# Padding the four slots of the split weights by 128 bytes each

**Trace summary.** One profiled execution on the slowest core, in us unless ns is written; L12 is line 12 of the kernel. 1 busy time (PEld: TensorE's weight loads), 2 busy tenths in 40 slices (PEclk: granted clock), 3 DMA queues, 4 the chain that ended last, 5 costly groups with the idle time before them and its releaser, 6 DMA issues.

```text
span 2650.7 us, 49016 instructions
## 1 busy us (share of the span) xinstructions
PE 2583.1 (97%) x17558; PEld 2540.4 (96%) x17558; DVE 1587.8 (60%) x2440; ACT 1179.2 (44%) x2007; POOL 176.3 (7%) x179
## 2 busy tenths in 40 slices
PE   8999799999999999999999999999999999999996
PEld 8999699999999999999998889999999999999996
DVE  7999867754533444455567876885544335444555
ACT  6887644543422334343344554554433223343333
POOL 3777000000000000000000000000000000000000
PEclk9999899999999999999999999999999999999998
DMA  8444344444444344445443223444445434444542
GB/s 277 143 136 135 97 144 143 141 144 155 163 153 146 130 154 144 152 167 165 146 153 105 87 72 125 157 140 157 144 154 172 147 129 145 154 143 154 174 143 81
DMA packets 119681, 382.52 MB, mean 144 GB/s; under 512 B 29985, under 2 KB 30369, under 8 KB 119329
## 3 DMA queue, kind: packets, MB, share of 16 engines
q1 hardware_dynamic: 99936, 373.20, 42.3%
q0 software_dynamic: 992, 6.25, 0.7%
q10 hardware_dynamic: 18688, 2.21, 0.6%
HBM read 375.32 MB, written 8.27 MB: 145 GB/s over the span
## 4 chain that ended last, share of the span: by engine, by line
PE 83%; DVE 9%; issue 5%; ACT 2%; DMA 1%; DVEq 1%; POOL 0%; ACTq 0%; SPq 0%; POOLq 0%
PE acc L393 27%; PE acc L395 26%; PE acc L394 26%; DVE w_lo L1155 2%; DVE sc L1346 2%; DMA w_raw<-in_w_in 1%; ACT w_hi L742 0%; POOL prods L341 0%; DVEq L1345 0%; PE acc L419 0%; PE sc L585 0%; PE acc L420 0%; PE acc L421 0%; DVE xr L1390 0%; DVE u_pad L1323 0%
## 5 line engine op out<-in xcount | busy, mean ns | idle before, releaser
L393 PE MATMUL acc<-xh,w_hi 128*128 128x320 f32 (+1 forms) x3648 | 1133.5, 311 | 9.7 <-DVE w_lo L1155 5.7
L395 PE MATMUL acc<-xh,w_lo 128*128 128x320 f32 (+1 forms) x3648 | 1131.3, 310 | 0.0
L394 PE MATMUL acc<-xl,w_hi 128*128 128x320 f32 (+1 forms) x3648 | 1126.8, 309 | 0.0
L742 ACT CAST w_hi<-w_raw 128x1024 fp32r<-128x1024 f32 (+2 forms) x680 | 704.8, 1072 | 520.4 <-PE acc L395 503.4
L1155 DVE TENSOR_TENSOR w_lo<-w_raw,w_hi 128x1024 fp32r<-128x1024 f32 (+2 forms) x680 | 835.5, 1268 | 158.0 <-ACT w_hi L742 158.0
L393 PEld LDWEIGHTS acc<-xh,w_hi 128*128 128x128 f32 x3648 | 686.9, 188 | 23.9 <-DVE w_lo L1155 12.2
L395 PEld LDWEIGHTS acc<-xh,w_lo 128*128 128x128 f32 x3648 | 688.6, 189 | 0.0
L394 PEld LDWEIGHTS acc<-xl,w_hi 128*128 128x128 f32 x3648 | 686.7, 188 | 0.5
L393 PE MATMUL acc<-h_split,w_hi 128*128 128x320 f32 x1408 | 435.3, 309 | 0.0
L394 PE MATMUL acc<-h_split,w_hi 128*128 128x320 f32 x1408 | 434.4, 309 | 0.0
L395 PE MATMUL acc<-h_split,w_lo 128*128 128x320 f32 x1408 | 434.4, 308 | 0.0
(11 more groups left out here) (221 smaller groups left out, 1833.2 us busy)
## 6 DMA issues: line engine op xcount, KB each, us to landing
w_raw<-in_up SPq DMA_DIRECT2D x352, 512.0 KB, 4.2
w_raw<-in_down SPq DMA_DIRECT2D x128, 704.0 KB, 4.8
w_raw<-in_w_in SPq DMA_DIRECT2D x64, 512.0 KB, 5.4
w_raw<-in_w_out SPq DMA_DIRECT2D x32, 512.0 KB, 4.4
w_raw<-in_w_q SPq DMA_DIRECT2D x32, 512.0 KB, 4.4
w_raw<-in_w_o SPq DMA_DIRECT2D x64, 256.0 KB, 2.8
w_raw<-in_w_kv SPq DMA_DIRECT2D x8, 512.0 KB, 4.1
out_y<-xr SPq DMA_DIRECT2D x4, 640.0 KB, 2.9
```

Of the source, the lines that this page charges most:

```text
L393: pe.matmul(out, wh, hi[:, k, 0:width], start=first, stop=False)
L394: pe.matmul(out, wh, lo[:, k, 0:width], start=False, stop=False)
L395: mm = pe.matmul(out, wl, hi[:, k, 0:width], start=False, stop=last)
L742: act.copy(w_hi[:, slot, 0:n], w_raw[:, slot, 0:n]).then_inc(hi_ready, 1)
```

**Old kernel.**

| what | value |
|---|---|
| time, median of 3 runs | 2651.91 us (2651.78 to 2653.94) |
| span of the profiled execution (no time of its own outside the profile is recorded) | 2650.7 us |
| TensorE matmul busy | 2583.1 us (97%), 17558 instructions |
| VectorE busy | 1587.8 us (60%) |
| ScalarE busy | 1179.2 us (44%) |
| mean granted TensorE clock | 0.992 of full speed |
| weights read from HBM | 375.32 MB in all, 145 GB/s over the span |

**Computes.**

```python
for l in range(DEPTH):                       # DEPTH = 2
    if l < N_A_LAYERS:                       # layer 0: gated convolution
        mix, st = conformer_conv(x, conv_a_prev[l], a_w_in[l], ..., a_w_out[l], a_b_out[l])
    else:                                    # layer 1: windowed attention on shared K and V
        q = (x @ b_w_q[j]).reshape(n, t, N_HEADS, HEAD_DIM)
        mix = sink_window_attention(q, k_ext, v_ext, key_valid, b_sinks[j]) @ b_w_o[j]
    x = layer_norm(DN_ALPHA * x + mix, ln_mix_g[l], ln_mix_b[l])
    f, st = conv_ffn(x, ffn_prev[l], f_w_up[l], f_w_dw[l], f_b_dw[l], f_w_down[l])
    x = layer_norm(DN_ALPHA * x + f, ln_ffn_g[l], ln_ffn_b[l])
    if l == N_A_LAYERS - 1:
        kv = (x @ w_kv).reshape(n, t, 2, N_KV_HEADS, HEAD_DIM)
        ...
```

**Change tried.** Each of the four slots of `w_hi` and of `w_lo` is made 32 elements (128 bytes) longer. A slot of 1408 elements is 5632 bytes, which is 11 times 512, so that all slots began at the same place modulo 512 bytes; a slot of 1440 elements is 5760 bytes, so that slots 0 to 3 begin 0, 128, 256 and 384 bytes further on. The pad isn't written or read. `w_raw` is as it was.

```diff
         CHUNK = HALF // 2 * P
         w_raw = sb("w_raw", [P, 4, CHUNK])
-        w_hi = sb("w_hi", [P, 4, CHUNK], F32R)
-        w_lo = sb("w_lo", [P, 4, CHUNK], F32R)
+        SLOT = CHUNK + 32
+        w_hi = sb("w_hi", [P, 4, SLOT], F32R)
+        w_lo = sb("w_lo", [P, 4, SLOT], F32R)
         params = sb("params", [P, n_params])
```

**Forecast.** The prediction took TensorE to bound the kernel, through the matmuls reading `w_hi` and `w_lo`. It summed 16,704 matmuls times no change and about nothing for the splits to 2652 us, range 2645 to 2658 us.

**Outcome.** About level: a run takes 0.34% more time than it did.

The kernel after the change takes 2662.35 us (median of 6 runs, 2658.75 to 2663.43) against 2652.41 us before (6 runs, 2651.27 to 2653.94). The ratio is 1.0034 with a 95% interval of 1.0024 to 1.0044: about 10 us slower, outside the range that was predicted.

What follows compares the result with a forecast made beforehand.

Steps and rivals of the forecast that it cites:

- It can act in one way alone: Whole kernel: only a weight tile's place modulo 512 bytes could matter, for how fast it is loaded, written or read.
- The pitch is the same. That speaks against a pitch set by collisions of addresses: First up and down stretches, 48 matmuls each: 146.5 and 146.7 ns despite unlike activation steps and traffic; expected to stay.
- the first term of its sum: All 16,704 matmuls that read the weight slots: no change in pitch.
- The splits: Copy into `w_hi`, subtraction into `w_lo`, 1072 and 1268 ns: 5% would move the chain 2.7 us; less expected.
- The strongest way to the other side: Tiles straddling 512-byte borders load slower: 12,528 matmuls at 1 ns, 12.5 us, 2664 us; slower by over 0.2% given 0.12.

**Why the prediction was wrong.**

**The main cause.** The change moves two of the four weight slots by 128 bytes modulo 256 relative to the activations. With that the matmuls of the four up stages (the products with the feed-forward up weights) that read the activations `xh` and `xl` follow each other every 147.6 ns instead of 146.4. That is 8.8 of the 10.6 us by which the profiled execution grew; the 2.0 us of the stages that are neither up nor down are not clear of scatter. Three runs show that the relative place is what counts. With all weights moved by 128 bytes and no slot padded the kernel took 2660.5 us. With the weights left in place and the activations moved down by 128 bytes (both modulo 512) it took 2661.0 us, and each matmul position of the second up stage had the same distance to the next as in that run, to 0.6 ns. With slots at different places that are multiples of 256 bytes apart it took 2653.2 us, and no matmul position of that stage changed by more than 0.1 ns.

**"It can act in one way alone": right in kind.** The prediction said that only the place of a tile could matter, since no instruction, byte or wait changes. The two traces have 49,016 instructions each. It looked for the place of a weight tile modulo 512 bytes; what counts is its place against the other operands, modulo 256.

**"The pitch is the same. That speaks against a pitch set by collisions of addresses": the step that failed.** The prediction compared the mean pitch (the distance from one matmul's start to the next) of an up stretch, 146.5 ns, and of a down stretch, 146.7 ns, whose activations step by 1288 and by 1280 bytes. It took their agreement as a sign that places don't matter, and so put the first term of its sum, 16,704 matmuls, at no change. The runs showed that the up stages' part of this term, 8448 matmuls, costs 8.8 us. The two means only happened to lie close: with all weights moved by 128 bytes the up and down stages have 147.4 and 146.7 ns. The two that were compared are means over 48 matmuls each. Matmul by matmul, the second up stage before the change ran from 141.7 to 154.2 ns, with the same value at the same tile in every group, while the places walk on by 8 bytes modulo 256 from one activation tile to the next. A list of single starts in the trace before would have raised the doubt, but not settled it: in the first down stage, where all tiles begin at the same place modulo 256, single distances also ran from 145 to 150 ns, in a pattern that repeats every five tiles.

**The splits, put at about nothing: right.** The copy took 1071 ns and the subtraction 1267, against 1072 and 1268.

**"The strongest way to the other side", 2664 us through tiles on a 512-byte border: near the time by luck, wrong in the way.** It asked for 1 ns more in three slots of four, in all stages. Measured was 1.6 ns more in slots 1 and 3 and 0.9 ns in slots 0 and 2 of the second up stage, and nothing in the down stages (622.7 to 622.5 us); a slot moved by 256 bytes, which puts its tiles across such a border, did not change.

**What hands on the cost from slot to slot.** Two thirds of the added pitch do not come from the moved slots' own distance. If unmoved slots kept 146.04 ns and moved ones had the 147.57 ns that they show with all weights moved, the mean of the second up stage would be 146.8 ns; it was 146.39 before and 147.64 after. The rest arises for the most part behind the borders between slots of unlike distance. In slots 0 and 2, whose distance from the activations modulo 256 is unchanged, the whole loss lies in the first three tiles behind the border to the slot before (146.8 to 149.7 ns a matmul); tiles 3 to 6 are as they were, and tile 7 is 1.4 ns faster. In slots 1 and 3 the first five tiles take 148.3 ns where they take 147.2 with all weights moved; the last three are nearly as in that run. So a matmul's pitch depends on what was read a few tiles earlier as well. The same pads dealt out the other way round, to slots 0 and 2, cost 4 us instead of 10. And the pads of the two tensors don't add: the pad of the high weights alone gave 2651.2 us, no difference clear of noise; the pad of the low weights alone 2658.1 us.

**What the Trainium skill says.** The Trainium skill, "TensorE: Matmul & The Clock Gate", section "Step-by-step: what each phase is for", has TensorE read weights and activations through two independent ports, so that loading the next weights takes no read bandwidth from the running matmul. If that were all, moving one operand against the other would cost nothing, 2652 us. The runs here show something more: moving the activations by 128 bytes modulo 512, and all other tensors by multiples of 512 bytes, moved single matmuls by up to 12.5 ns and the kernel by 8 to 9 us. Whether the two reads take anything from each other was not measured apart.

**What stays open.** By what mechanism relative places modulo 256 set the pitch was not found. Reads that collide are a guess; no run separates the weight load from the stream of activations, no shift between 0 and 256 bytes other than 128 was tried, and no rule was found that gives the pitch of a tile from the places. Nor does distance from the activations matter everywhere: in the down stages, moving all weights by 128 bytes left the mean at 146.67 ns, while a pad of one weight tensor alone took it to 146.3 or 146.1.

**What to carry to other kernels.**

Where TensorE never waits, its matmuls can still follow each other at a pace that depends on where the operands lie in memory; list single starts before calling a mean pitch a constant, and look for a pattern that repeats with the tiles. Padding of buffers isn't neutral: here pads of the same 128 bytes gave nothing clear of noise, +4, +5 or +10 us by which tensor or slot got them, in the down stages alone a gain of 2 us when one tensor got them, and multiples of 256 bytes gave nothing. When a tensor is resized or added ahead of matmul operands for some other reason, keep their places modulo 256, or a comparison of two versions may measure the move as well.

**What the runs showed of the hardware.**

In the second up stage the distance between two starts is a property of the position: at 96 positions over 40 groups it repeats to 1 ns, the step of the records, before and after the change, with VectorE, ScalarE and 150 GB/s of DMA traffic at work on the same memory. Its means lie on steps of about 0.83 ns (141.7, 142.5, 143.3, 145.0, ..., 154.2). Neighbouring matmuls of equal shape differ by up to 11 ns before the change, and the same matmul moves by up to 12.5 ns when either operand is shifted by 128 bytes. A disturbance can die out: behind a border between slots the distances of the undisturbed run came back, to 0.1 ns, after three tiles in the change (tiles 3 to 6 of slots 0 and 2) and after four with the pads dealt out the other way round (slots 1 and 3). In that run's slots 0 and 2 the distances that all-moved weights show did not appear within eight tiles. In the first down stage, with all places equal modulo 256, the distances ran from 145 to 150 ns before the change and repeated every five tiles, not by position in the group.
